# Expert 0's input columns by one-hot products, with the expert lists built inside expert 0

### Which function is being tuned?

```python
def _hier_moe(x, w_group, b_group, w_exp_router, b_exp_router, w_e_gate, w_e_up, w_e_down):
    g_logits = (xt @ w_group + b_group)
    g_prob = jax.nn.softmax(g_logits, axis=-1)
    g_idx = jnp.argmax(g_logits, axis=-1)
    g_w = g_prob[rows, g_idx]
    e_logits = (xt @ w_exp_router + b_exp_router).reshape(N, N_GROUPS, EXPERTS_PER_GROUP)[rows, g_idx]
    top_v, top_i = lax.top_k(e_logits, TOP_K)          # TOP_K = 2
    weights = g_w[:, None] * jax.nn.softmax(top_v, axis=-1)
    expert = g_idx[:, None] * EXPERTS_PER_GROUP + top_i
    ...
    def expert_rows(args):
        xb, e = args
        h = jax.nn.silu(xb @ w_e_gate[e]) * (xb @ w_e_up[e])
        return h @ w_e_down[e]
    ...
    y = segment_sum(y_rows * row_w[:, None], row_tok)
# layer: x = LayerNorm(alpha * x + mix(x)); out = LayerNorm(alpha * x + moe(x))
```

### Which lines change?

`xe` for expert 0 is made directly: for each token tile and each 128 columns of `x2`, that block of `x2` is the stationary side and `sel` the moving one, so the result lands as columns; 32 products take the place of 8 products with 512 moving columns, a copy and 4 transposes. The two banks are opened by one product of zeros each, and ScalarE copies each half once. On VectorE the late `places`/`select` come ahead of the routing weights. The lists are made once, on partitions 0 to 63, after the first of the four steps of expert 0's first half; a small product with the identity copies `t` and `w` to partitions 64 to 127 after that half. GpSimd clears `xg` in two halves, the first of them earlier.

```diff
@@ memory
+        def columns_0(half):
+            return bank[:, 4 + half, 0:4 * ROWS].rearrange("p (k n) -> p k n", n=ROWS)
...
-        first_x, first_t, first_w = small("first_x", EXPERTS, I32), small("first_t", EXPERTS), small("first_w", EXPERTS)
+        first_x, first_tw = small("first_x", EXPERTS, I32), small("first_tw", 2 * EXPERTS)
+        first_t, first_w = first_tw[:, 0:EXPERTS], first_tw[:, EXPERTS:2 * EXPERTS]
...
-        ids = at("ids", 136, [P, 2 * TT, 2 * EXPERTS])
+        ids = at("ids", 138, [P, 2 * TT, 2 * EXPERTS])
+        zeros_bf = at("zeros_bf", 137.5, [P, 2 * P], BF16)
...
@@ GpSimd
+            pool.wait_ge(xe_turned, 1)
+            pool.memset(xg[0:ROWS, 0:D // 2], 0.0).then_inc(xg_clear, 1)
             pool.wait_ge(x2_stored, 16 * TT)
+            pool.wait_ge(first_built, 1)
+            pool.memset(xg[0:ROWS, D // 2:D], 0.0).then_inc(xg_clear, 1)
             pool.wait_ge(first_idx, 1)
-            pool.wait_ge(xe_turned, 1)
-            pool.memset(xg[0:ROWS, :], 0.0).then_inc(xg_clear, 1)
-            pool.wait_ge(xg_clear, 1)
+            pool.wait_ge(xg_clear, 2)
             for e in range(1, EXPERTS):
                 if e > 1:
                     pool.wait_ge(xe_turned, e)
@@ -845,12 +852,9 @@
                 finished(n + 1)
                 act.activation(stored_rows(dst[:, :]), by_rows(bank[:, b, :]), ACT.Identity, scale=w).then_inc(yhi_ok, 1)
 
-            act.wait_ge(picked, 1)
-            for half in range(2):
-                copy(rows_0[:, 256 * half:256 * half + 256], bank[:, 4, 256 * half:256 * half + 256]).then_inc(rows_ok, 1)
-            act.wait_ge(xe_turned, 1)
-            for half, ok in enumerate((xe_ok, xe_rest)):
-                copy(xe[:, 4 * half:4 * half + 4, :], bank[:, 5, :].rearrange("p (k h n) -> p h k n", h=2, n=ROWS)[:, half, :, :]).then_inc(ok, 1)
+            for half, (turned_half, ok) in enumerate(((picked, xe_ok), (xe_turned, xe_rest))):
+                act.wait_ge(turned_half, 1)
+                copy(xe[:, 4 * half:4 * half + 4, :], columns_0(half)).then_inc(ok, 1)
             act.wait_ge(x2_stored, 16 * TT)
             for t in range(TT):
                 act.activation(x2[:, t, :], x2[:, t, :], ACT.Copy, scale=ALPHA).then_inc(x2a_ok, 1)
@@ -1400,21 +1404,21 @@
                 return ap.unsqueeze(2).to_broadcast([P, 2 * TT, n])
 
             tt(ids[:, :, 0:EXPERTS], mem[:, :, :], per_pick(val_f[:, :], 32), ALU.mult).then_inc(ids_ok, 1)
-            dve.wait_ge(exp_ok, 2)
-            step(dve.tensor_reduce(red[:, :], exps_t, AX, ALU.add))
-            step.wait()
-            step(dve.scalar_tensor_tensor(red[:, :], diff, 1.0, red[:, :], ALU.add, ALU.mult))
-            step.wait()
-            step(dve.reciprocal(wts[:, 0:TT], red[:, :]))
-            step.wait()
-            step(tt(wts[:, TT:2 * TT], wts[:, 0:TT], diff, ALU.mult))
-            step.wait()
-            tt(ids[:, :, EXPERTS:2 * EXPERTS], mem[:, :, :], per_pick(wts[:, :], 32), ALU.mult).then_inc(ids_w_ok, 1)
             dve.wait_ge(ranked, 2)
             dve.wait_ge(members_ok, 2)
             places(late)
             step.wait()
             select(late)
+            dve.wait_ge(exp_ok, 2)
+            step(dve.tensor_reduce(red[:, :], exps_t, AX, ALU.add))
+            step.wait()
+            step(dve.scalar_tensor_tensor(red[:, :], diff, 1.0, red[:, :], ALU.add, ALU.mult))
+            step.wait()
+            step(dve.reciprocal(wts[:, 0:TT], red[:, :]))
+            step.wait()
+            step(tt(wts[:, TT:2 * TT], wts[:, 0:TT], diff, ALU.mult))
+            step.wait()
+            tt(ids[:, :, EXPERTS:2 * EXPERTS], mem[:, :, :], per_pick(wts[:, :], 32), ALU.mult).then_inc(ids_w_ok, 1)
             af = addr_f[:, :]
             exp_row = over_c[:, 0:32]
             for k in range(2):
@@ -1426,8 +1430,8 @@
             tt(hot_r[:, :, :], iota_r[:, :].unsqueeze(1).to_broadcast([P, 2 * TT, ROWS]), per_pick(af[:, 0:8], ROWS), ALU.is_equal).then_inc(hot_r_ok, 1)
             dve.wait_ge(first_built, 1)
             dve.tensor_scalar(first_x[0:ROWS, :], bank[0:ROWS, 3, 0:EXPERTS], float(NO_ROW), None, ALU.add).then_inc(first_idx, 1)
-            step(dve.tensor_scalar(first_t[:, :], bank[:, 3, 0:EXPERTS], float(NO_ROW), None, ALU.add))
-            dve.tensor_copy(first_w[:, :], bank[:, 3, EXPERTS:2 * EXPERTS]).then_inc(first_ready, 1)
+            dve.tensor_scalar(first_t[0:ROWS, :], bank[0:ROWS, 3, 0:EXPERTS], float(NO_ROW), None, ALU.add).then_inc(first_low, 1)
+            dve.tensor_copy(first_w[0:ROWS, :], bank[0:ROWS, 3, EXPERTS:2 * EXPERTS]).then_inc(first_low, 1)
 
             step(tt(prod[:, :, :], mem[:, :, :], exp_row.unsqueeze(1).to_broadcast([P, 2 * TT, 32]), ALU.mult))
             step.wait()
@@ -1470,6 +1474,8 @@
                 rows = h_rows[0:ROWS, :].rearrange("q (h b p) -> q h b p", b=2, p=P)
                 tt(rows, bank[ROWS:P, 0, :].rearrange("q (h p b) -> q h b p", b=2, p=P), rows, ALU.mult).then_inc(h_ok, 1)
 
+            dve.wait_ge(first_built, 2)
+            dve.tensor_copy(first_tw[ROWS:P, :], bank[ROWS:P, 3, 0:2 * EXPERTS]).then_inc(first_ready, 1)
             gate_up_rows(0)
             dve.wait_ge(ovf_turned, 1)
             step(dve.tensor_copy(ovf_row[0:1, 0:16], bank[0:1, 7, 256:272]))
@@ -1829,42 +1835,50 @@
                                          start=k == 0, stop=k == min(t, TT - 1))
                 last.then_inc(ranked, 1)
 
-            def pick_rows(t):
-
-                for h in range(2):
-                    last = pe.matmul(bank[ROWS * h:ROWS * h + ROWS, 4, :], sel[:, t, :], x2[:, t, 512 * h:512 * h + 512],
-                                     start=t == 0, stop=t == TT - 1)
+            def zero_columns():
+
+                pe.wait_ge(consts_ok, 1)
+                pe.wait_ge(x2t_rest, 1)
+                for half in range(2):
+                    pe.matmul(bank[:, 4 + half, 0:4 * ROWS], ones_bf[:, :], zeros_bf[:, :], start=True, stop=False)
+
+            def pick_columns(t, ks):
+
+                for k in ks:
+                    last = pe.matmul(columns_0(k // 4)[:, k % 4, :], x2[:, t, P * k:P * k + P], sel[:, t, :],
+                                     start=False, stop=t == TT - 1 and k % 4 == 3)
                 return last
 
             keep_warm(3)
             pe.wait_ge(members_ok, 1)
             rank(range(TT - 1))
-            keep_warm(3)
+            zero_columns()
+            keep_warm(2)
             pe.wait_ge(sel_ok, 1)
-            for t in range(TT - 2):
-                pick_rows(t)
+            pick_columns(0, range(KD))
+            pick_columns(1, range(4))
             pe.wait_ge(members_ok, 2)
             rank((TT - 1, TT))
-            pick_rows(TT - 2)
+            pick_columns(1, range(4, KD))
+            pick_columns(2, range(KD))
             pe.wait_ge(sel_ok, 2)
-            pick_rows(TT - 1).then_inc(picked, 1)
-            def lists_part(js):
-
-                for j in js:
-                    for side in (0, ROWS):
-                        last = pe.matmul(bank[side:side + ROWS, 3, 0:2 * EXPERTS], hot_r[:, j, :], ids[:, j, :], start=j == 0, stop=j == 2 * TT - 1)
-                return last
-
-            pe.wait_ge(z_ok, 2 * TT)
-            pe.wait_ge(ids_ok, 1)
-            pe.wait_ge(hot_r_ok, 1)
-            pe.wait_ge(ids_w_ok, 1)
-            lists_part(range(3))
-            for k in range(NEAR):
-                pe.wait_ge(rows_ok, 1 + k // 2)
-                last = pe.transpose(bank[:, 5, P * k:P * k + P], rows_0[:, P * k:P * k + P], ident[:, :])
-            last.then_inc(xe_turned, 1)
-            lists_part(range(3, 2 * TT)).then_inc(first_built, 1)
+            pick_columns(TT - 1, range(4)).then_inc(picked, 1)
+            pick_columns(TT - 1, range(4, KD)).then_inc(xe_turned, 1)
+
+            def first_lists():
+
+                pe.wait_ge(z_ok, 2 * TT)
+                pe.wait_ge(ids_ok, 1)
+                pe.wait_ge(ids_w_ok, 1)
+                pe.wait_ge(hot_r_ok, 1)
+                for j in range(2 * TT):
+                    last = pe.matmul(bank[0:ROWS, 3, 0:2 * EXPERTS], hot_r[:, j, :], ids[:, j, :], start=j == 0, stop=j == 2 * TT - 1)
+                last.then_inc(first_built, 1)
+
+            def lists_again():
+
+                pe.wait_ge(first_low, 2)
+                pe.matmul(bank[ROWS:P, 3, 0:2 * EXPERTS], ident[0:ROWS, 0:ROWS], first_tw[0:ROWS, :], start=True, stop=True).then_inc(first_built, 1)
 
             def turn_x(s):
 
@@ -1878,9 +1892,11 @@
             def loaded_m(n):
                 pe.wait_ge(m_loaded[n % MRING], 16 * (n // MRING + 1))
 
-            def gate_up_half(half, gate, up):
+            def gate_up_half(half, gate, up, lists=False):
 
                 for k in range(4):
+                    if lists and k == 1:
+                        first_lists()
                     for side, w in ((0, gate), (ROWS, up)):
```

(23 more changed lines are left out.)

### What did one profiled run look like?

How to read it: one execution, slowest core, us unless ns; L and a number is a source line. 1 busy time by engine, 2 the same in 40 slices (tenths; PEclk the granted TensorE clock), 3 DMA queues, 4 the chain that set the end, 5 groups by cost and what they waited for, 6 DMA issues and landing times.

```text
span 1254.8 us, 16243 instructions
## 1 busy us (share of the span) xinstructions
PE 1227.2 (98%) x6142; PEld 824.5 (66%) x6142; DVE 662.0 (53%) x962; ACT 426.3 (34%) x611; POOL 61.0 (5%) x68
## 2 busy tenths in 40 slices
PE   9999999999999999999999999999999999989887
PEld 7888888888888888888888886333343343333333
DVE  5497765336365347338434757344454445444447
ACT  5778773223342333333343412211111111111115
POOL 0000000000000000000006200100000000000000
PEclk9999999999999999999999999999999999999999
DMA  7333322363323223222223599999999999999994
GB/s 243 103 91 97 102 63 88 102 173 92 93 68 101 84 67 100 84 84 84 84 67 101 175 411 401 368 411 411 417 415 410 415 417 417 411 415 416 414 422 204
DMA packets 143421, 286.09 MB, mean 228 GB/s; under 512 B 11781, under 2 KB 109173, under 8 KB 118784
## 3 DMA queue, kind: packets, MB, share of 16 engines
q1 hardware_dynamic: 140048, 278.85, 59.6%
q0 software_dynamic: 2544, 4.25, 1.1%
q10 hardware_dynamic: 768, 2.16, 0.4%
HBM read 284.91 MB, written 4.33 MB: 230 GB/s over the span
## 4 chain that ended last, share of the span: by engine, by line
PE 86%; DMA 9%; DVE 3%; ACT 1%; issue 1%; SPq 0%; DVEq 0%; ACTq 0%; POOL 0%; POOLq 0%
PE bank L1563 18%; PE bank L1565 18%; PE bank L1564 18%; PE bank L1885 15%; DMA m_raw<-in_w_e_up_dram 9%; PE bank L1917 7%; PE bank L1941 4%; PE bank L1875 1%; PE bank L1910 1%; DVE wo_lo L916 1%; PE bank L1634 1%; PE bank L1703 1%; PE bank L1625 0%; PE bank L1627 0%; PE bank L1626 0%
## 5 line engine op out<-in xcount | busy, mean ns | idle before, releaser
L1885 PE MATMUL bank<-m_raw,xe 128*64 128x512 f32 x1024 | 233.4, 598 | 12.6 <-DMA m_raw<-in_w_e_up_dram 12.5
L916 DVE TENSOR_TENSOR w_lo<-raw,w_hi 128x1024 fp32r<-128x1024 f32 x120 | 148.2, 1238 | 175.5 <-ACT w_hi L574 174.3
L1563 PE MATMUL bank<-xt_hi,w_hi 128*128 128x512 f32 x576 | 225.2, 391 | 0.7 <-DVE xt_lo L916 0.7
L1565 PE MATMUL bank<-xt_hi,w_lo 128*128 128x512 f32 x576 | 224.2, 389 | 0.0
L1564 PE MATMUL bank<-xt_lo,w_hi 128*128 128x512 f32 x576 | 224.1, 389 | 0.0
L912 DVE TENSOR_TENSOR x<-x,bank 128x1024 f32<-128x1024 f32 x120 | 141.2, 1218 | 100.0 <-PE bank L1941 99.1
L574 ACT ACTIVATE w_hi<-raw 128x1024 fp32r<-128x1024 f32 x120 | 125.9, 1057 | 163.7 <-PE bank L1565 158.6
L1885 PEld LDWEIGHTS bank<-m_raw,xe 128*64 128x64 f32 x1024 | 71.5, 136 | 134.1 <-issue 132.6
L1563 PEld LDWEIGHTS bank<-xt_hi,w_hi 128*128 128x128 f32 x576 | 108.1, 188 | 24.6 <-issue 1.6
L1565 PEld LDWEIGHTS bank<-xt_hi,w_lo 128*128 128x128 f32 x576 | 108.1, 188 | 22.5
L1564 PEld LDWEIGHTS bank<-xt_lo,w_hi 128*128 128x128 f32 x576 | 108.2, 188 | 22.0
(11 more groups left out here) (283 smaller groups left out, 1659.5 us busy)
## 6 DMA issues: line engine op xcount, KB each, us to landing
m_raw<-in_w_e_gate_dram SPq DMA_DIRECT2D x64, 1024.0 KB, 26.6
m_raw<-in_w_e_up_dram SPq DMA_DIRECT2D x64, 1024.0 KB, 27.3
m_raw<-in_w_e_down_dram SPq DMA_DIRECT2D x64, 1024.0 KB, 27.5
raw<-in_w_in_dram SPq DMA_DIRECT2D x88, 512.0 KB, 3.8
raw<-in_w_ret_o_dram SPq DMA_DIRECT2D x16, 512.0 KB, 3.4
raw<-in_w_lru_o_dram SPq DMA_DIRECT2D x16, 384.0 KB, 3.3
raw<-in_w_out_dram SPq DMA_DIRECT2D x8, 512.0 KB, 3.7
x_rows<-in_x_dram SPq DMA_DIRECT2D x4, 512.0 KB, 5.2
```

Of the source, the lines that this page charges most:

```text
L916: return dve.tensor_tensor(dst, a, b_r.bitcast(F32), ALU.subtract)
L1563: pe.matmul(dst, sh, mh, start=first and x == 0, stop=False)
L1565: ins = pe.matmul(dst, sl, mh, start=False, stop=last and x == n - 1)
L1885: last = pe.matmul(bank[side:side + ROWS, 0, :], xe[:, 4 * half + k, :], w[:, FE * k:FE * k + FE], start=half == 0 and k == 0, stop=half = ...
```

### How long did it take before?

| what | value |
|---|---|
| time, median of 3 runs | 1257.58 us (1255.99 to 1257.82) |
| span of the profiled execution | 1254.8 us (its own time was not recorded beside it) |
| mean granted TensorE clock | 0.998 |
| PE busy | 1227.2 us (98%) |
| PEld / DVE / ACT / POOL busy | 66% / 53% / 34% / 5% |
| HBM traffic | 289 MB, 230 GB/s over the span |
| chain that ended last | PE 86%, DMA 9%, DVE 3%, ACT 1% |

### Faster or slower?

The edit hardly moved the run time (+0.23%).

| | before | after |
|---|---|---|
| time, median of 8 runs each | 1256.92 us (1255.99 to 1257.82) | 1259.53 us (1258.21 to 1261.98) |
| ratio, 95% interval | | 1.0023 [1.0013, 1.0033] |
| span of the profiled execution (its own time) | 1254.8 us | 1257.8 us (1259.64 us) |
| mean granted clock | 0.998 | 0.998 |

Slower by 2.9 us by the ratio, interval 1.6 to 4.1 us, where 1.3 us faster was forecast. The ratio is a separate estimate from the same runs; the two medians differ by 2.6 us. The time lies outside the range of 1254.0 to 1258.6 us, and slower by more than 0.2% had been given a chance of 0.06: the ratio lies there, with an interval that reaches down to 0.13%.

A forecast was written before the change was run, and what follows sets the result against it. The weight stream was taken to bound the kernel: first gate product 2.2 us earlier, lists cost back about 0.9 us, stream resumes 1.3 us earlier, so 1257.6 - 1.3 = 1256.3 us, range 1254.0 to 1258.6 us.

The forecast's parts named there:

- the stream of expert weights: Weight DMA up to 1219.6 us: sets the end; fixed bytes must pass, so only time when DMA engines starve can be won.
- starves once: DMA share 0.06 in 785 to 786 us, all 21 slots full until expert 0's first half ends.
- the end moves with that moment: If expert 0's first half ends earlier, the stream resumes earlier and the end moves by about as much: 1.3 us.
- the price of one column product: Expert 0's column products: two passes over 64 columns at 0.061 us each, 0.122 us a product.
- the 16 products behind the late ranks: Column products ahead of the first half of the columns, from 778.24 us: 1.95 us, to 780.2 us.
- the forecast 780.9 us: Start of expert 0's first gate product, instead of 783.18 us: 2.2 us won.
- the strongest way to the other side: Stationary load costs twice: 16 products last 3.9 us, gate products start at 782.9 us, time 1258.2 us; no separate chance.
- The lists inside the first half: Lists made within expert 0's first half cost back 16 x 0.055, about 0.9 us.
- From the end of the first half of the columns to the first gate product: Ahead of expert 0's gate products: 0.73 us, as before from turned rows to first gate product.
- VectorE's new order: VectorE work before the late ranks: given no size of its own; the slow case has it give nothing back.
- The copy of the lists to the other partitions: In expert 0's second half: lists copied in 0.1 to 0.2 us, no starved stretch added behind the restart.

### Why was the prediction wrong?

**What holds.** The forecast said that the end is set by the stream of expert weights, that this stream starves once, while all 21 slots of its ring are full until the first half of expert 0's gate and up products ends, and that the end moves with that moment. The runs bear it out. The table takes the moment from the issue of weight unit 22 in each profile (787.01 us before), and beside it the next wait of the same queue, unit 23 (790.07 us before), which the second half releases:

| kernel | issue of unit 22 | issue of unit 23 | time, 95% interval (all against before) |
|---|---|---|---|
| changed, stationary blocks split in two sides | -1.32 us | -0.92 us | -0.8 us (-1.9 to 0.4) |
| changed, rows summed the old way | -0.20 us | +0.20 us | 0.5 us (-0.6 to 1.6) |
| before, column products alone | +1.45 us | +1.45 us | 1.6 us (0.5 to 2.8) |
| changed | +1.53 us | +1.93 us | 2.9 us (1.6 to 4.1) |
| changed, measured again | +1.59 us | +1.99 us | 2.5 us (1.4 to 3.6) |
| before, ten idle products ahead of expert 0 | +2.42 us | +2.42 us | 1.4 us (0.3 to 2.5) |
| changed, 32 moving columns | +8.32 us | +8.72 us | 8.5 us (6.5 to 10.4) |

In every row the interval of the time holds the shift of unit 23; the shift of unit 22 lies just under it for the changed kernel.

**The main cause of the outcome.** The 32 column products, which make expert 0's input columns with blocks of `x2` as the stationary side, cost 0.23 us each, and they end so late that the stream restarts 1.5 us later. Put into the kernel before alone, they made it slower by 1.6 us; taken out of the changed kernel alone, they left a time that can't be told from before (ratio 1.0004, interval 0.9995 to 1.0013).

**The step that failed** is the price of one column product. The forecast took 0.122 us, two passes of 0.061 us, from transposes with 64 moving columns. Measured in the kernel after were 4.54 us of weight loads for 40 records, 0.113 us a record and 0.23 us a product (two records). So the 16 products behind the late ranks (the small products that give the last tokens their places) took 3.6 us instead of 1.95 us up to the copy of the first half of the columns. The higher price also brought two effects that were not in the sum. The twelve products ahead of the ranks took 2.6 us and held the ranks up by 0.7 us. And the last four products, whose columns the second copy takes, stand on TensorE ahead of the first gate product. At 0.12 us each they would have hidden behind the first copy, at 0.23 us they did not. That copy was done at 783.15 us, and the first gate product started at 783.56 us.

```profile
782.77 0.38 ACT L581 ACTIVATE xe<-bank 128x256 f32<-128x256 f32 x1 [5.39 <-PE bank L1848]
```

The three together, 0.7 us, 1.65 us and 0.25 us, are the 2.6 us from the forecast 780.9 us to 783.56 us. The forecast named this failure itself, as the strongest way to the other side: a load of twice the price, 3.9 us for the 16 products and a first gate product at 782.9 us, 1258.2 us in all. Without the held-up ranks that still came out short.

The row to read was another, and it was in the trace of before. These are the loads of line 1817 (the idle products with the identity), of line 1771 (transposes of 128 partitions) and of line 1875 (transposes of 64 partitions, those that the forecast read), kernel before. The numbers are the shortest, median and longest ns of one record:

```profile
L1817 PEld LDWEIGHTS bank<-ident x16: 186/192/192, 770.5 to 775.7; 128*128 128x128 f32 x16
```

```profile
L1771 PEld LDWEIGHTS bank<-ident,x x32: 137/140/143, 752.3 to 771.8; 128*128 128x128 f32 x32
```

```profile
L1875 PEld LDWEIGHTS bank<-ident,xg x32: 134/138/142, 790.0 to 827.2; 64*128 64x128 f32 x32
```

The column products of the kernel after, and those of the kernel with two sides:

```profile
L1848 PEld LDWEIGHTS bank<-sel,x x64: 186/192/192, 776.0 to 783.3; 128*128 128x128 f32 x64
```

```profile
L1849 PEld LDWEIGHTS bank<-sel,x x128: 133/138/138, 776.2 to 780.4; 128*64 128x64 f32 x128
```

A float32 product with 128 stationary columns loads in 0.192 us in the records, a transpose with as many in 0.140 us: a transpose is no measure for a product. The number of partitions is not what differs: products of 64 partitions by 128 columns (line 1941 before) also have records of 0.183 us. A record is longer than its share of a row of them, since records overlap, so a price is read from how long a whole row takes. The idle products would have given it: six of their loads, at 773.48 us in the kernel before, kept PEld busy for 0.74 us, 0.12 us each.

That the stationary side sets the pace, and not the moving one, is shown in two ways. With the moving side cut from 64 to 32 columns, 24 records still took 2.75 us. With the stationary side cut into two blocks of 64 columns that go to different halves of the output partitions, the same sums took 0.060 us in place of each 0.113 us, although there were twice as many instructions. It is the changing of halves that gains; the smaller width alone would give nothing: the list products have 64 stationary and 64 moving columns in both kernels, and took 0.73 us / 20 = 0.037 us a record before, where they change halves, and 0.87 us / 15 = 0.058 us in the kernel after, where all go to one half, and two of those are 0.116 us.

The Trainium skill, "TensorE: Matmul & The Clock Gate", section "LDWEIGHTS (loading the stationary operand)", states that a load costs its column count over 1.2 in ns, whatever the number of partitions. For 128 columns that is 107 ns, an estimate by that rule, and the 0.113 us measured for a record of the column products agrees. The transposes do not follow it: with 128 columns too, eight of them took 0.49 us, 0.061 us each, and here the measurement decides. The Trainium skill, "TensorEngine Tiling (Array Packing)", section "Key Properties", states that different tiles can load and multiply in parallel; the 0.060 us for two loads of 64 columns on alternating sides agrees, against 0.058 us for each single list product on one side.

**The other terms.** The lists inside the first half were put at 0.9 us; they took 0.87 us in the chain, and that half became 1.0 us longer. From the end of the first half of the columns to the first gate product 0.73 us were put; it took about 1 us, for the four products named above. VectorE's new order made the late `sel` (the 0/1 matrix that picks the last tokens' rows) ready 0.7 us earlier where the ranks were on time. The copy of the lists to the other partitions was put at 0.1 to 0.2 us and at no loss to the stream. It took 0.26 us between the two halves, and in all five profiles with the copy there unit 23 was 0.40 us later than the shift of unit 22 explains. In the two profiles without it, those of the kernel before with one edit, it was not.

**What stays open.** The changed kernel is 2.5 to 2.9 us slower for a first release that is 1.5 to 1.6 us and a second that is 1.9 to 2.0 us later; the lower ends of its intervals are 1.4 and 1.6 us. The remaining 0.5 to 1 us may be scatter. That the 0.40 us at the second release reaches the end is not shown, since no run took the copy of the lists out alone. The price of one to one rests mainly on the large delay, 8.3 us; the ten idle products delayed the stream by 2.4 us and cost 1.4 us (0.3 to 2.5). Neither does any run show the kernel with two sides to be faster than before: its interval holds 1.

### What carries over to other kernels?

Before a product is turned round so that the large operand is stationary, count the loads: with 64 or fewer moving columns against 128 stationary ones, float32, the load set the pace here (0.113 us a record, two records a product), and its price is read from products of the same type and the same stationary width, not from transposes. Two blocks of 64 columns that alternate between the halves of the output partitions took 0.060 us together, and one block of 128 columns 0.113 us. Where a ring of prefetched weights is full and the end is bound by the stream, the first release of a slot is worth about its time, though here it stood 468 us before the end. Look at the second release too: what is moved out of the first half and put behind it delays that one. Products put into a queue ahead of the release, also early ones that look free, are on the path: the twelve early ones held the ranks up by 0.7 us.

### What did the runs show of the hardware?

With 32 moving columns against 128-by-128 stationary blocks, a kernel that leaves out half of expert 0's places, TensorE shows no idle time: PE and PEld were both busy for the whole of 779.0 to 785.0 us, yet the granted clock fell from 1.00 to 0.50 (2.4 to 1.2 GHz) between 779.5 and 780 us. At the lower level a record of the same products took 8.27 us / 40 = 0.21 us instead of 0.113 us, and gate and list products ran at that level from 787.59 us until after 793 us (0.84 as the mean of 793 to 794 us, 1.00 behind it). With 64 moving columns and the same loads the clock stayed at 1.00 from 764 to 796 us. So halving the moving work did not make this stage shorter: with half the moving work, the restart of the stream behind the first half of expert 0 came 6.8 us later than in the changed kernel (795.33 against 788.54 us), and the kernel took 1265.32 us against 1259.00 us on the same chip. Why the clock fell no run shows.
